# A hybrid decoder layer on one core: where the merge's chunks, gates and running sums are requested, and which engine empties its products from PSUM

## The edit

- SyncE: at `mul(w, 0)` the first gate half of tile w+1 and its running sum are requested; at `mul(w, 1)` the second gate half stands ahead of `load_w(w+3)`. 
- Chunks are no longer loaded at their "chunk" entries but by `prefetch` at `mul(w, 0)`: in pass 3 three a tile from the fifth tile on, in passes 4 and 5 three in the first tile, then one a tile for two tiles ahead. The entries of pass 3 themselves move: from the sixth tile on, one, one, one, one, two, two.
- The running sum is loaded into `u`; `res` holds only what is stored.
- VectorE's gate reads the product from PSUM and writes `res`, and a "more" tile then adds `u`. ScalarE has no evacuation for these tiles. TensorE's wait for entry r-2 becomes a wait for `first_made` or `gated` where r-2 is such a product; `EMPTIED` counts the others.
- The first two products of each pass wait chunk by chunk.
- In the mixer `denominators` moves from quarter 3 to quarter 2 (behind `scaled_cb`), and ScalarE's `normalise_probabilities` ahead of `copies`.

```diff
@@ dense_order
-            if p == 3 and j >= NJ // 2:
-                seq.append(("chunk", p + 1, 2 * (j - NJ // 2) + c))
+            if p == 3 and j >= 5:
+                seq += [("chunk", p + 1, kk) for kk in ((0,), (1,), (2,), (3,), (4, 5), (6, 7))[2 * (j - 5) + c]]
@@
+EMPTIED = {}
+for _d in RING:
+    EMPTIED[_d] = len(EMPTIED) + 1 - sum(1 for _e in EMPTIED if _e[0] == "mul" and TILES[_e[1]].kind in ("first", "more"))
+RINGED_ORDER = list(RING)
@@ load_sides becomes load_side(w, c), one half a call, with the same waits; load_prev:
-                sp.wait_ge(stored[b], stores_before(w))
-                p, j = divmod(w - MERGE0, NJ)
-                if p == 6 and j >= 2:
-                    sp.wait_ge(a_lo_made, 64 + 8 * 3 + j - 1)
-                sp.dma_start(res[:, b, :, :].rearrange("p c t -> p (c t)"),
+                if TILES[w - 2].kind == "more":
+                    sp.wait_ge(merged, BEFORE[w - 2] + 2)
+                sp.wait_ge(stored[b], 16 * ((w - 9) // 2 + 1))
+                sp.dma_start(u[:, b, :, :].rearrange("p c t -> p (c t)"),
@@
+            def prefetch(p, j):
+
+                if p == 3 and j >= NJ // 2:
+                    for kk in range(3 * (j - NJ // 2), min(3 * (j - NJ // 2) + 3, KT)):
+                        load_chunk(4, kk)
+                elif 4 <= p < 6:
+                    for kk in ((0, 1, 2) if j == 0 else (j + 2,)):
+                        if kk < KT:
+                            load_chunk(p + 1, kk)
@@ SyncE's walk
-                elif op == "chunk":
-                    load_chunk(w, c)
...
                     p, j = divmod(w - MERGE0, NJ)
+                    ahead = MERGE0 <= w + 1 < NT
                     if c == 0 and w >= 2 and TILES[w - 1].kind in ("first", "more"):
                         store_upto(w - 1)
+                    if c == 0 and ahead:
+                        load_side(w + 1, 0)
+                        if TILES[w + 1].kind == "more":
+                            load_prev(w + 1)
+                    if c == 0 and p >= 3:
+                        prefetch(p, j)
                     if c == (3 if w == 0 else 1):
                         if w >= 2:
                             store_upto(w - 1)
                         if j == NJ - 1 and -1 <= p < 3:
                             for cc in range(2):
                                 load_half(p + 1, cc)
+                        if ahead:
+                            load_side(w + 1, 1)
                         if w + 3 < NT:
                             load_w(w + 3)
-                        if MERGE0 <= w + 1 < NT:
-                            load_sides(w + 1)
-                            if TILES[w + 1].kind == "more":
-                                load_prev(w + 1)
@@ TensorE, product
-                    pe.wait_ge(a_lo_made, splits(p, c))
+                    if (w - MERGE0) % NJ:
+                        pe.wait_ge(a_lo_made, splits(p, c))
...
                 for kk in range(KT):
+                    if w >= MERGE0 and (w - MERGE0) % NJ == 0:
+                        pe.wait_ge(a_lo_made, splits(p, c) - KT + kk + 1)
@@ TensorE, ringed
-                    pe.wait_ge(evacuated, r - 1)
+                    was = RINGED_ORDER[r - 2]
+                    kind = TILES[was[1]].kind if was[0] == "mul" else was[0]
+                    if kind in ("first", "more"):
+                        pe.wait_ge(first_made if kind == "first" else gated, BEFORE[was[1]] + was[2] + 1)
+                    else:
+                        pe.wait_ge(evacuated, EMPTIED[was])
@@ ScalarE, begin
-                else:
-                    nc.scalar.activation(v, bank, ACT.Copy).then_inc(evacuated, 1)
@@ ScalarE, mixer
+                if i == 3 and 0 <= n + 1 < UNITS:
+                    normalise_probabilities(n + 1)
                 if i == 3 and n + 2 < UNITS:
                     copies(n + 2)
-                if i == 3 and 0 <= n + 1 < UNITS:
-                    normalise_probabilities(n + 1)
@@ VectorE, front ("first" and "more" now share this)
+                        if c == 0:
+                            dve.wait_ge(stored[b], stores_before(w))
                         dve.wait_ge(side_loaded[s], count)
-                        nc.vector.scalar_tensor_tensor(v, side[:, s, :], 1.0, v, ALU.add, ALU.mult).then_inc(gated, 1)
-                        dve.wait_ge(gated, BEFORE[w] + c + 1)
-                        dve.wait_ge(prev_loaded[b], prevs(w))
-                        nc.vector.tensor_tensor(o, o, v, ALU.add).then_inc(merged, 1)
+                        dve.wait_ge(multiplied, r + 1)
+                        nc.vector.scalar_tensor_tensor(o, side[:, s, :], 1.0, ring[:, r % 2, :], ALU.add, ALU.mult).then_inc(
+                            first_made if t.kind == "first" else gated, 1)
+                        if t.kind == "more":
+                            dve.wait_ge(gated, BEFORE[w] + c + 1)
+                            dve.wait_ge(prev_loaded[b], prevs(w))
+                            nc.vector.tensor_tensor(o, o, v, ALU.add).then_inc(merged, 1)
@@ VectorE, mixer
-                if i == 3 and 0 <= n + 1 < UNITS:
+                if i == 2 and 0 <= n + 1 < UNITS:
                     denominators(n + 1)
```

More of the change, by code:

```diff
@@ L521, in trunk @@
         prev_loaded = [st.sem(f"prev{b}_loaded") for b in range(2)]
-        gated, merged, out_made = st.sem("merge_gated"), st.sem("merged"), st.sem("out_made")
+        first_made, gated, merged, out_made = [st.sem(n) for n in ("first_made", "merge_gated", "merged", "out_made")]
         in_loaded = [st.sem(f"attention_in{b}_loaded") for b in range(2)]
@@ L572, in unit @@
             return n % G, n // G % 2, n % 2, n // G
-        def merged_before(w):
-            p, j = divmod(w - MERGE0, NJ)
-            return 48 * (p // 4) + 2 * (NJ * (p % 4) + j)
         def half_done(eng, g):
             w, c = MERGE0 + g // 2, g % 2
-            if TILES[w].kind == "out":
-                eng.wait_ge(out_made, BEFORE[w] + c + 1)
-            else:
-                eng.wait_ge(merged, merged_before(w) + c + 1)
+            made = {"first": first_made, "more": merged, "out": out_made}[TILES[w].kind]
+            eng.wait_ge(made, BEFORE[w] + c + 1)
         def side_half(w, c):
@@ L624, in store @@
                 else:
-                    sp.wait_ge(merged, merged_before(w) + 2)
+                    sp.wait_ge(first_made if t.kind == "first" else merged, BEFORE[w] + 2)
                 to = scratch["m"] if t.kind in ("first", "more") else scratch[t.name]
@@ L647, in all_scans_stored, with load_side @@
                     sp.wait_ge(y_stored[b], 16 * len(range(b, n, 3)))
-            def load_sides(w):
+            def load_side(w, c):
                 t = TILES[w]
[L651 to L663, removed]
+                g, s, _ = side_half(w, c)
+                if g >= 3:
+                    half_done(sp, g - 3)
+                else:
+                    sp.wait_ge(tapped, 3 * 96)
+                tok = slice(t.slab * SLAB + c * HALF, t.slab * SLAB + (c + 1) * HALF)
+                if t.kind == "out":
+                    sp.dma_start(side[:, s, :].rearrange("p (t c) -> p t c", c=P),
+                                 a["x"][0, tok, t.e * P:(t.e + 1) * P].rearrange("(t p) c -> p t c", p=P)).then_inc(side_loaded[s], 16)
+                else:
+                    row0 = (0 if t.name == "attn" else D) + t.e * P
+                    sp.dma_start(side[:, s, :], scratch["g"][row0:row0 + P, tok]).then_inc(side_loaded[s], 16)
@@ L824, in ringed @@
                 elif op == "dtturn":
-                    pe.wait_ge(evacuated, ring_after("mul", 0, 3))
+                    pe.wait_ge(evacuated, EMPTIED["mul", 0, 3])
                     for t in range(NBLK):
@@ L980, in begin @@
                 t, b = TILES[w], slot(w)
-                if w >= 3 and c == 0:
+                if w >= 3 and c == 0 and t.kind not in ("first", "more"):
                     act.wait_ge(stored[b], stores_before(w))
@@ L1212, in front @@
                             if tap == 0:
-                                dve.wait_ge(evacuated, r + 1)
+                                dve.wait_ge(evacuated, EMPTIED[op, w, c])
                             else:
@@ L1218, in front @@
                     elif t.kind == "silu":
-                        dve.wait_ge(evacuated, r + 1)
+                        dve.wait_ge(evacuated, EMPTIED[op, w, c])
                         nc.vector.scalar_tensor_tensor(o, v, 1.0, o, ALU.add, ALU.mult).then_inc(silu_made, 1)
-                    elif t.kind == "first":
+                    elif t.kind in ("first", "more"):
                         g, s, count = side_half(w, c)
-                        dve.wait_ge(evacuated, r + 1)
+                        if c == 0:
+                            dve.wait_ge(stored[b], stores_before(w))
                         dve.wait_ge(side_loaded[s], count)
```

(11 more changed lines are left out.)

23 lines of the change are left out of this document (11 added, 12 removed).

## The program it belongs to

```python
y_a = (y_a * jax.nn.silu(z_a)) @ w_attn_proj          # 1024 x 1024
y_b = y.reshape(b, s, SSM_WIDTH) @ w_ssm_proj          # 2048 x 1024
merged = jax.nn.sigmoid(g_a) * y_a + jax.nn.sigmoid(g_b) * y_b
return x + gate[:, None] * (merged @ w_out)            # 1024 x 1024
```

## Where the time went without the edit

| | us |
|---|---|
| median of three runs | 3492.34 |
| the profiled execution | 3493.05 |
| its span | 3491.0 |
| TensorE busy | 3081.7 (88%) |
| ScalarE busy | 1693.2 (49%) |
| VectorE busy | 1627.8 (47%) |
| mean granted clock of TensorE, as a share | 0.941 |

### Profiler output for the unedited kernel

How to read it: one execution, slowest core, us unless ns; L and a number is a source line. 1 busy time by engine, 2 the same in 40 slices (tenths; PEclk the granted TensorE clock), 3 DMA queues, 4 the chain that set the end, 5 groups by cost and what they waited for, 6 DMA issues and landing times.

```text
span 3491.0 us, 41063 instructions
## 1 busy us (share of the span) xinstructions
PE 3081.7 (88%) x14966; PEld 2400.1 (69%) x14966; DVE 1627.8 (47%) x2598; ACT 1693.2 (49%) x3402; POOL 513.6 (15%) x535
## 2 busy tenths in 40 slices
PE   2499999999999889999999999989897877778688
PEld 1376788888887667777777777767675656556567
DVE  4621222566312455555788855466666562222231
ACT  1537422344213996555666656566556562111122
POOL 0000000000000322222122232323222230000000
PEclk7599999999999999999999999999999888888899
DMA  5212233323333443444444444456666553445443
GB/s 182 90 53 78 86 96 97 95 88 95 97 97 110 130 128 126 136 138 134 128 136 138 134 127 152 132 181 189 190 201 203 171 169 111 127 127 160 131 153 105
DMA packets 329302, 455.61 MB, mean 131 GB/s; under 512 B 25312, under 2 KB 236816, under 8 KB 328080
## 3 DMA queue, kind: packets, MB, share of 16 engines
q1 hardware_dynamic: 325424, 451.77, 41.6%
q10 hardware_dynamic: 3680, 1.22, 0.1%
HBM read 314.21 MB, written 138.69 MB: 130 GB/s over the span
## 4 chain that ended last, share of the span: by engine, by line
PE 64%; ACT 9%; DMA 8%; DVE 7%; issue 5%; SPq 2%; POOL 1%; DVEq 0%; ACTq 0%; POOLq 0%
PE trunk_psum_ring L805 55%; DMA res<-scr_m 3%; DMA a_lo<-scr_y 2%; DMA h_lo<-scr_y 2%; DVE w_lo L1191 1%; PE trunk_psum_y L900 1%; PE trunk_psum_score L853 1%; DVE res L1216 1%; PE trunk_psum_st L907 1%; PE trunk_psum_y L901 1%; DMA a_lo<-scr_attn 1%; ACT sc L1076 1%; PE trunk_psum_av_cb L919 1%; ACT L974 1%; ACT w_hi L945 1%
## 5 line engine op out<-in xcount | busy, mean ns | idle before, releaser
L805 PE MATMUL trunk_psum_ring<-h_hi,w_hi 128*128 128x512 f32 x3232 | 1327.1, 411 | 103.7 <-DVE h_lo L1257 34.2
L805 PE MATMUL trunk_psum_ring<-h_lo,w_hi 128*128 128x512 f32 x3232 | 1280.9, 396 | 0.0
L805 PE MATMUL trunk_psum_ring<-h_hi,w_lo 128*128 128x512 f32 x3232 | 1280.1, 396 | 0.0
L805 PEld LDWEIGHTS trunk_psum_ring<-h_hi,w_hi 128*128 128x128 f32 x3232 | 616.2, 191 | 311.5 <-issue 71.8
L805 PEld LDWEIGHTS trunk_psum_ring<-h_lo,w_hi 128*128 128x128 f32 x3232 | 617.1, 191 | 141.8 <-issue 11.9
L805 PEld LDWEIGHTS trunk_psum_ring<-h_hi,w_lo 128*128 128x128 f32 x3232 | 615.1, 190 | 142.1
L1191 DVE TENSOR_TENSOR w_lo<-raw,w_hi 128x1024 fp32r<-128x1024 f32 x217 | 275.2, 1268 | 491.5 <-ACT w_hi L945 491.0
L1216 DVE SCALAR_TENSOR_TENSOR res<-xin,convw,res 128x512 f32<-128x512 f32 x288 | 233.7, 811 | 132.7 <-ACT halo L1011 68.5
L1138 POOL TENSOR_TENSOR xend<-xdt,dec_toend 128x512 f32<-128x512 f32 x64 | 81.5, 1273 | 1105.4 <-DVE xdt L1291 1105.4
L945 ACT ACTIVATE w_hi<-raw 128x1024 fp32r<-128x1024 f32 x217 | 229.5, 1058 | 17.0 <-DMA raw<-in_w_out 5.6
L1220 DVE SCALAR_TENSOR_TENSOR res<-u,res 128x512 f32<-128x512 f32 x96 | 69.9, 728 | 344.5 <-ACT u L992 344.5
(11 more groups left out here) (185 smaller groups left out, 3999.3 us busy)
## 6 DMA issues: line engine op xcount, KB each, us to landing
row<-scr_rowcum SPq DMA_DIRECT2D x64, 512.0 KB, 5.6
raw<-in_w_in_xbc SPq DMA_DIRECT2D x48, 512.0 KB, 4.0
scr_xbc<-res SPq DMA_DIRECT2D x48, 512.0 KB, 4.8
side<-scr_g SPq DMA_DIRECT2D x96, 256.0 KB, 5.4
scr_m<-res SPq DMA_DIRECT2D x48, 512.0 KB, 8.2
raw<-in_w_in_zm SPq DMA_DIRECT2D x32, 512.0 KB, 4.1
scr_zm<-res SPq DMA_DIRECT2D x32, 512.0 KB, 5.1
raw<-in_w_in_g SPq DMA_DIRECT2D x32, 512.0 KB, 4.0
```

What stands on the lines that cost most here:

```text
L805: last = nc.tensor.matmul(bank, wv[:, kk, :], hv[:, kk, cols], start=(kk == 0 and step == 0), stop=(kk == KT - 1 and step == 2))
```

## Expected

Until about 2907.7 us the merge's products stand between mixer units; afterwards waits, not an engine, bound the kernel. Savings of 37.1 + 111.9 + 2.5 + 38 = 189.5 us from 3493.05 gave 3304 us, range 3265 to 3358.

## On the chip

Faster: a run takes 5.6% less time than it did.

| | before | after |
|---|---|---|
| median | 3493.4 us (4 runs) | 3297.79 us (4 runs, 3296.03 to 3302.33) |
| span of the profiled execution | 3491.0 | 3296.0 |
| ratio, with its 95% interval | | 0.9441 (0.9425 to 0.9458) |

The account below looks back on a forecast made before the run.

Parts of the forecast that it names:

- Passes 4 to 6: Tail passes without the mixer: 3x89.6 = 268.8 us forecast against 380.7 before, 111.9 us less.
- Second half of pass 3: First stretch without the mixer, from 2907.74 us: 53.9 us forecast against 91.0 before, 37.1 us less.
- Pass 7: Last pass: only its first product gets faster, 5.60 us instead of 8.11 at the lower clock, 2.5 us less.
- The chain to T+4.1: ScalarE's and VectorE's steps after a tile's last product (end T): the low chunk is made by T+4.1 us, pass-start waits about 0.
- chunk 0: First chunk of a pass: asked for about T+5, wanted at T+12.3, perhaps 2 us late, but only ScalarE would wait.
- Part with the mixer: Stretch up to about 2907.7 us: moved calls and early sides and sums save 38 us, bounds -20 and +73.
- 18 + 5 + 6: Mixer part during the merge: 18 us from five mid-pass stalls, 5 at borders of passes, 6 of clock regained.
- DMA: Pass 5: 235 GB/s at a share of 0.75 instead of 143 at 0.46; fits, with longer landings.
- rival 1: Running sum binds in passes 5 and 6 if landings stretch past 13 us: 48 us less saved, 3352; 8 in 100.
- rival 3: Clock does not come back: each tail tile starts at the lower level, 2.5 us a tile, 3374 us; 4 in 100.
- Rival 4: Slower than before: VectorE releases banks late in passes 0 to 2; 3520 us at a mean wait of 4.5; 2 in 100.
- the tail: The part from about 2907.7 us on, only products and no mixer: forecast to lose 151.5 us.

Follow-up runs that it names:

- x3: The changed kernel with TensorE waiting again for all eight low chunks before the first product of a pass; 3322.03 us, ratio 0.9521.
- x0: The changed kernel run and traced again, unaltered; 3296.69 us, ratio 0.9444.
- x1: The changed kernel with the two moved mixer calls put back (denominators in quarter 3, copies ahead of normalise_probabilities); 3317.55 us, ratio 0.9508.
- x4: The changed kernel with gate halves and running sum requested late, where the old kernel did, behind load_w(w+3); 3327.49 us, ratio 0.9537.
- x6: The changed kernel with a copy out of PSUM of the same size ahead of each gate; 3304.36 us, ratio 0.9474.
- x7: The changed kernel without prefetch, each chunk requested at its entry in the order; 3354.74 us, ratio 0.9621.
- x2: The kernel before the change with only chunks requested ahead by prefetch and pass 3's chunk entries moved; 3390.19 us, ratio 0.9721.
- x10: The changed kernel, buffers from side on aligned to 128 bytes, seven of pass 3's chunks per half not waiting for the last store; 3297.46 us, ratio 0.9442.

## Afterwards

### Why the prediction was right

- **Passes 4 to 6.** 380.7 - 268.8 = 111.9 forecast, 114.4 measured. The 2.5 are pass 5, whose products take 5.44 us, not the 5.60 I had read off pass 6 for all passes: two buffers, two steps. The added waits by chunk cost nothing, since TensorE's busy time fills these windows.
- **Second half of pass 3:** 53.9 forecast, 54.9 measured; one product waited 1.7 us for ScalarE's evacuation instead of 0.3. Pass 4 started after a wait of 0.7 us for ScalarE. **Pass 7:** 2.5 and 2.6.
- **The chain to T+4.1** is what x3 shows from the other side (3.7 to 4.0 us of wait at passes 5 to 7). TensorE had no wait at the starts of passes 5 to 7, so if chunk 0 was late, it never reached it.
- **Part with the mixer:** 38 forecast, 42.0 measured (13.1 before pass 0, where the first product already starts 1.5 us earlier; 7.3 against x0). The sum is right, its terms only in part, and that they add up is to some degree luck. Before pass 0 I had 9. In passes 0 to 3 I had 18 + 5 + 6 = 29 us for the moved calls and the early sides and sums together, without a split; 29.0 came. Of the stalls this counts on, 55.3 - 37.5 = 17.8 us went, against 23 forecast: those around the starts of passes 0, 1 and 3, for which I had given 5, stayed (8.8, 4.2 and 10.7 before, 8.4, 4.4 and 12.6 after). A term that I had not in the sum, the wait for `vt`, fell by 4.1. In the middle of a pass, where I let 1.2 us of wait remain with ScalarE as the releaser, 2.2 remained with `xdt`, which I had not named. The moved calls have 6.7 to 14.0 us of the merge by x1, the early sides and sums 14.9 (3.2 + 5.9 + 5.8) to 20.6 by x4, the second figure against x0 each time, so their split is known only roughly.
- **DMA.** 235 GB/s at a share of 0.75 forecast, 242 at 0.71 measured. "With longer landings" was wrong for the two loads that it was about, 8.4 went to 6.4 and 9.2 to 7.1, and right for `raw` and the gate halves (by 0.5 and 0.6). The argument against rival 1, that the loads are now spread, is not what happened: five requests still stand in one bunch. Why the last two of them land sooner stays open; x4, with both gate halves in the bunch again, has 9.3 for the chunk. The 6.4 us against a lead of 13 is what left rival 1 without ground.
- **Rivals.** The granted clock was 1.00 in passes 4 to 6, against rival 3. What I had put against that rival, a wait of over 3 us before each tile of pass 5, held for six of the eight tiles. The rule weighed beside it is from "TensorE: Matmul & The Clock Gate" of the Trainium skill, section "A second HAM failure mode: psum-queue depth-cycling". This trace does not agree with it: two banks alternate through the 48 products of passes 4 to 6 without any idle moment between them, and pass 7, with 14 waits of 0.3 us between its products, has 0.99. Rival 4, the slower one, is what x6 tested: its mechanism costs 0 in the tail, and the whole run is 7 to 11 us slower with the gate at twice its length.

### What to carry to other kernels

When engines walk one list and each wait stalls all behind it, look for the loop: a load requested where it is wanted, behind an event that itself waits for the load's user. Requesting it one or two tiles ahead was worth 57 to 100 us here, by x7 and x2. A place in the queue has its price too: a chunk behind `raw` alone landed in 5.7 us (x7), one behind `raw`, both gate halves and the sum in 9.2, and a store moved behind fourteen loads took 7.6 us instead of 2.6 (x10). When TensorE is the only work left in a stage, take one clean product from the trace and multiply: for the tail it gave 151.5 us of gain, and 153.0 came. And compare two traces of one kernel before reading a small difference between stages.

### What the hardware showed that I had not expected

The step of a 128x512 float32 matmul, weights reloaded each time, was 226.7 ns, 229.0 or 232.4 to 233.3 at a granted clock of 1.00, and moving the buffers in SBUF (on-chip memory) changed it, with the program's work the same: x5 moved only the buffers from `side` on, by 32 bytes, and went from 233.3 to 229.0. From 233.3 to 226.7 is 2.9% in the stages that are nothing but matmuls, 25 us of this kernel. Which rule of the addresses does it is not shown.
